# Output projection in single fp32 products instead of three products of rounded halves

## The diff under test

The output projection multiplies mix and `w_out` as they are, in fp32, 8 products for each bank. The rounded values and the rests of both, the instructions that wrote them and their semaphores are gone; the last two blocks of mix are copied by ScalarE from PSUM to where the others lie. As slots 4, 5, 12 and 13 hold no halves of `w_out` any more, the order of the slots for the expert pieces is changed: four pieces (before: two) can be loaded before the projection begins.

```diff
-OUT_HI = (13, 5, 4, 12)
-TURN = (6, 14, 0, 4, 8, 10, 12, 2)
+TURN = (4, 6, 14, 12, 0, 8, 10, 2)
...
-    order += [("piece", 0), ("wout", 0), ("piece", 1), ("piece", 2)]
-    order += [("piece", m) for m in range(3, PIECES)]
+    order += [("piece", 0), ("piece", 1), ("wout", 0)]
+    order += [("piece", m) for m in range(2, PIECES)]
...
-        return 0, FREED[{6: ("w", 7), 14: ("w", 8), 0: "attention", 2: "logits"}.get(slot, "mix")]
+        return 0, FREED[{4: ("w", 5), 6: ("w", 7), 14: ("w", 8), 12: ("w", 8), 0: "attention", 2: "logits"}.get(slot, "mix")]
...
                         for number, k in enumerate(MIX_ORDER):
-                            if t == 0 and n == 0 and k % 2 == 0:
-                                pe.wait_ge(wout_lo_ready, at(lay, 4, number // 2 + 1))
...
+                            if t == 0 and n == 0:
+                                if k % 2 == 0:
+                                    loaded(pe, lay, "wout", k // 2)
...
-                            ins = mm(B(name)[:, :], mix_hi[:, k, rows], hi, start=(number == 0), stop=False)
+                            ins = mm(B(name)[:, :], mix[:, k, rows], wout[k // 2][:, k % 2, cols],
+                                     start=(number == 0), stop=(number == 7))
                             if t == 0 and n == 0 and number == 0:
                                 ins.then_inc(freed, 1)
-                            mm(B(name)[:, :], mix_hi[:, k, rows], lo, start=False, stop=False)
-                            ins = mm(B(name)[:, :], mix_lo[:, k, rows], hi, start=False, stop=(number == 7))
                         ins.then_inc(fullsem(name), 1)
...
-                wout_lower(0)
...
-                wout_lower(1)
...
                     a_norm(i)
-                    if i in (2, 7):
-                        wout_lower(2 + i // 7)
-                    if i in (4, 5, 8):
-                        mix_lower((4, 5, 8).index(i))
-                for j in range(2):
-                    mix_low(("YA", j), YA + j, 1 + j)
...
-                    if n < 2:
-                        wout_high(n)
...
-                    if i in (0, 4):
-                        wout_high(2 + i // 4)
-                    if i == 1:
-                        ac.wait_ge(yc_ready, at(lay, 2, 2))
-                        mix_higher(0)
...
                     if i == 11:
-                        mix_high(("YA", 0), YA)
+                        copy_out(("YA", 0), mix[:, YA])
-                mix_high(("YA", 1), YA + 1)
+                copy_out(("YA", 1), mix[:, YA + 1])
```

More of the change, by code:

```diff
@@ L191, in trunk @@
                 nc.sbuf_tensor("w_lo_last", [P, 3, SLOT], F32R) as w_lo_last, \
-                nc.sbuf_tensor("wout_lo", [P, X_HI_SLOT - IN_SLOTS, SLOT], F32R) as wout_lo, \
+                nc.sbuf_tensor("wout_raw", [P, X_HI_SLOT - IN_SLOTS, SLOT], F32R), \
                 nc.sbuf_tensor("x_hi", [P, KD, S], F32R) as x_hi, \
@@ L204, in trunk @@
         X = sb("X", [P, NT, D])
-        with nc.sbuf_tensor("x_lo", [P, KD, S], F32R) as x_lo, \
-                nc.sbuf_tensor("mix_lo", [P, 8, S], F32R) as mix_lo:
+        with nc.sbuf_tensor("x_lo", [P, KD, S], F32R) as x_lo:
             pass
@@ L211, in trunk @@
         slot_i = sb("slot_i", [P, PAIRS], I32)
-        x_hi_flat = x_hi[:].rearrange("p k s -> p (k s)")
         w_lo = [part[:, n] for part, size in ((w_lo_first, 4), (w_lo_middle, 2), (w_lo_last, 3)) for n in range(size)]
[L216 to L220, removed]
+        wout = [ring[:, n].rearrange("p (c f) -> p c f", c=2) for n in OUT_RAW]
         ident = cst[:, IDENT:IDENT + P]
@@ L306, in trunk @@
             sem(n) for n in ("x_hi_ready", "w_hi_ready", "w_lo0_ready", "w_lo_ready", "w_last_ready"))
-        wout_hi_ready, wout_lo_ready, mix_hi_ready, split_hi, split_ready = (
-            sem(n) for n in ("wout_hi_ready", "wout_lo_ready", "mix_hi_ready", "split_hi", "split_ready"))
         small_ready = sem("small_ready")
@@ L411, in _ @@
                     else:
-                        if n == 2:
+                        if n == TURN.index(0):
                             sp.dma_start(ln1_gb, ln1[lay].partition_broadcast(P)).then_inc(ln1_in, 16)
@@ L713, in _ @@
                         for number, k in enumerate(MIX_ORDER):
-                            if t == 0 and n == 0 and k % 2 == 0:
-                                pe.wait_ge(wout_lo_ready, at(lay, 4, number // 2 + 1))
[L716 to L720, removed]
+                            if t == 0 and n == 0:
+                                if k % 2 == 0:
+                                    loaded(pe, lay, "wout", k // 2)
+                                if k == YC:
+                                    pe.wait_ge(yc_ready, at(lay, 2, 2))
+                                if k == YD:
+                                    read_out(pe, ("YD", NT - 1), lay)
+                                if k in (YB, YB + 1):
+                                    read_out(pe, ("in", SC_B + k - YB), lay)
+                                if k in (YA, YA + 1):
+                                    read_out(pe, ("YA", k - YA), lay)
                             rows, cols = slice(t * P, (t + 1) * P), slice(n * 512, (n + 1) * 512)
-                            hi, lo = (a[k // 2].rearrange("p (c f) -> p c f", c=2)[:, k % 2, cols]
-                                      for a in (wout_hi, wout_low))
-                            ins = mm(B(name)[:, :], mix_hi[:, k, rows], hi, start=(number == 0), stop=False)
+                            ins = mm(B(name)[:, :], mix[:, k, rows], wout[k // 2][:, k % 2, cols],
+                                     start=(number == 0), stop=(number == 7))
                             if t == 0 and n == 0 and number == 0:
                                 ins.then_inc(freed, 1)
-                            mm(B(name)[:, :], mix_hi[:, k, rows], lo, start=False, stop=False)
-                            ins = mm(B(name)[:, :], mix_lo[:, k, rows], hi, start=False, stop=(number == 7))
                         ins.then_inc(fullsem(name), 1)
@@ L1056, in w_lower_last @@
                         .then_inc(w_last_ready, 1)
[L1058 to L1068, removed]
                 def short_conv():
@@ L1166, in _ @@
                 a_max(2)
[L1168 to L1172, removed]
                 for i in range(NT * MLA_H):
@@ L1442, in a_turned @@
                     act(pt_a[:, i % 4], B(("TA", i))[:, :], ACT.Copy).then_inc(freesem(("TA", i)), 1)
[L1444 to L1452, removed]
                 r = slice(NOPE, QK)
@@ L1481, in _ @@
                 nc.scalar.preload_act_table_set("exp_and_others")
-                def mix_higher(n):
-                    for k in MIX_ORDER[2 * n:2 * n + 2]:
-                        act(mix_hi[:, k], mix[:, k], ACT.Copy).then_inc(split_hi, 1)
                 for n in range(NT):
```

## The computation

```python
for l in range(DEPTH):
    proj = x @ w_in[l]
    ...
    mix = jnp.concatenate([y_a, y_b, y_c, y_d], axis=-1) @ w_out[l]
    x = layer_norm(DEEPNORM_ALPHA * x + mix, ln1_g[l], ln1_b[l])
    moe = expert_choice_moe(x, w_router[l], b_router[l], w_gate[l], w_up[l], w_down[l])
    x = layer_norm(DEEPNORM_ALPHA * x + moe, ln2_g[l], ln2_b[l])
```

## The kernel as it stood

| | |
|---|---|
| median of 3 runs | 1551.42 us (1551.14 to 1551.48) |
| profiled execution, its own time / span | 1553.28 us / 1551.3 us |
| busy PE, DVE, ACT | 1378.7, 491.4, 299.6 us |
| mean granted TensorE clock | 0.971 |
| read from HBM | 451.18 MB |

### Profiler output for the unedited kernel

The page is one execution under the profiler, slowest core; times in us unless marked ns, Lnnn a source line. Parts: engine busy times, 40 slices in busy tenths (PEclk is TensorE's granted clock), DMA queues, the critical chain, the costliest instruction groups (busy, mean ns, idle before and its releaser), DMA issues.

```text
span 1551.3 us, 14745 instructions
## 1 busy us (share of the span) xinstructions
PE 1378.7 (89%) x6044; PEld 683.3 (44%) x6044; DVE 491.4 (32%) x895; ACT 299.6 (19%) x515; POOL 129.1 (8%) x104
## 2 busy tenths in 40 slices
PE   6999899799998988889689998987999988889883
PEld 5666567333333323323277564763333333323331
DVE  5764654401110111100459367443101110101105
ACT  2435540100000000000143536120000000000000
POOL 1330001000000000000253100000000000000003
PEclk9999999799999999999999999989999999999997
DMA  9200332799999999999850012357999999999991
GB/s 383 92 1 1 136 137 82 302 415 428 428 427 428 426 427 428 428 428 429 340 211 0 1 55 96 149 204 288 430 427 426 427 429 426 427 428 428 428 422 62
DMA packets 42482, 462.62 MB, mean 298 GB/s; under 512 B 6704, under 2 KB 7344, under 8 KB 14000
## 3 DMA queue, kind: packets, MB, share of 16 engines
q1 hardware_dynamic: 32544, 434.72, 66.5%
q0 software_dynamic: 4032, 14.68, 2.5%
q10 hardware_dynamic: 5840, 12.29, 2.3%
HBM read 451.18 MB, written 10.49 MB: 298 GB/s over the span
## 4 chain that ended last, share of the span: by engine, by line
PE 62%; DMA 21%; DVE 8%; issue 4%; ACT 2%; POOL 2%; SPq 0%; POOLq 0%; ACTq 0%; DVEq 0%
DMA ring<-w_moe 20%; PE bank L799 18%; PE bank L820 10%; PE bank L482 10%; PE bank L772 7%; PE bank L724 2%; PE bank L728 2%; PE bank L727 2%; PE bank L435 2%; PE bank L544 1%; PE bank L623 1%; DVE X L1281 1%; PE bank L702 1%; DVE X L903 1%; PE bank L514 1%
## 5 line engine op out<-in xcount | busy, mean ns | idle before, releaser
L799 PE MATMUL bank<-ring,work 128*64 128x512 f32 x2048 | 448.7, 594 | 36.2 <-DMA ring<-w_moe 24.4
L799 PEld LDWEIGHTS bank<-ring,work 128*64 128x64 f32 x2048 | 166.4, 137 | 308.3 <-issue 245.2
L820 PE MATMUL bank<-ring,work 128*64 128x512 f32 x1024 | 231.2, 597 | 28.1 <-DMA ring<-w_moe 16.3
L1281 DVE TENSOR_TENSOR X<-X,bank 128x512 f32<-128x512 f32 x128 | 87.9, 687 | 314.2 <-PE bank L772 314.0
L1267 DVE TENSOR_TENSOR work<-work,bank 128x512 f32<-128x512 f32 x32 | 22.0, 688 | 498.6 <-PE bank L799 497.1
L820 PEld LDWEIGHTS bank<-ring,work 128*64 128x64 f32 x1024 | 77.0, 136 | 170.0 <-issue 143.1
L772 PE MATMUL bank<-work 128*128 128x512 f32 x256 | 125.5, 620 | 13.1 <-ACT work L1568 11.2
L1557 ACT ACTIVATE work<-bank 128x512 f32<-128x512 f32 x64 | 38.0, 597 | 358.7 <-PE bank L435 358.7
L482 PE MATMUL bank<-x_hi,w_hi 128*128 128x512 f32 x288 | 79.9, 422 | 6.7 <-ACT x_hi L1332 6.7
L772 PEld LDWEIGHTS bank<-work 128*128 128x128 f32 x256 | 40.7, 188 | 98.5 <-DVE X L1281 45.0
L997 DVE SCALAR_TENSOR_TENSOR bank<-X,par,bank 128x512 f32<-128x512 f32 x120 | 79.9, 750 | 0.9 <-DVE ring L971 0.9
(11 more groups left out here) (184 smaller groups left out, 1369.9 us busy)
## 6 DMA issues: line engine op xcount, KB each, us to landing
ring<-w_moe SPq DMA_DIRECT2D x192, 2048.0 KB, 29.4
ring<-w_in SPq DMA_DIRECT2D x18, 1024.0 KB, 17.2
ring<-w_out SPq DMA_DIRECT2D x8, 1024.0 KB, 23.6
out<-X POOLq DMA_DIRECT2D x12, 512.0 KB, 9.6
X<-out ACTq DMA_DIRECT2D x2, 2048.0 KB, 8.5
x_rows<-X ACTq DMA_DIRECT2D x8, 512.0 KB, 2.6
X<-x_in SPq DMA_DIRECT2D x4, 512.0 KB, 7.5
work<-ln SPq DMA_DIRECT2D x2, 1024.0 KB, 5.1
```

The costliest lines, as they stand in the source:

```text
L799: ins = mm(B((kind, pair, n))[64 * e:64 * e + 64, :], xsT[:, k, 64 * e:64 * e + 64], w[:, e, n * 512:(n + 1) * 512], start=(k == 0), stop= ...
L820: ins = mm(B(("O", pair, n))[64 * e:64 * e + 64, :], hidT[:, k, 64 * e:64 * e + 64], w[:, i, e], start=(k == 0), stop=(k == KD - 1))
L1281: nc.vector.tensor_tensor(X[:, t, cols], X[:, t, cols], B(name)[:, :], ALU.add)\
```

## A guess before measuring

TensorE was taken to set the pace in the output projection before the experts; 2 x (17.2 more for products - 3.5 given back) = 27.4 us on 1551.4 gave 1578.8, predicted as 1579 us, range 1571 to 1586.

## Measured

The edit cost 1.1% of the run time.

| | before | after |
|---|---|---|
| median of the runs | 1551.39 us (1551.14 to 1551.48) | 1568.51 us (1564.94 to 1571.33) |
| ratio, 95% interval | | 1.0109 (1.0087 to 1.0131) |
| profiled execution, its own time / span | 1553.28 / 1551.3 us | 1564.94 / 1563.1 us |
| busy PE, DVE, ACT | 1378.7, 491.4, 299.6 us | 1396.2, 465.0, 279.8 us |
| mean granted TensorE clock | 0.971 | 0.973 |

The kernel is 17 us slower (13.5 to 20.3 by the interval). One run of the kernel before among those of the experiments, 1663.64 us at a granted clock of 0.833, fell in a slower state of the chip and is left out of every ratio.

A forecast was written before the change was run, and what follows sets the result against it.

The forecast's parts named there:

- The price of a product: Output projection: a full fp32 product costs 0.955 us as in the scatter at L772, making each layer 17.2 us longer.
- The forecast's 61.2 us: Output projection: a bank of eight full fp32 products takes 7.65 us, a layer's eight banks 61.2 us instead of 44.0.
- The copies gave back: Attention before the projection: removing copies of halves on ScalarE and VectorE gives back 3 to 4 us per layer.
- three waits of TensorE for VectorE: Attention: TensorE waits 1.17, 0.70 and 0.60 us where copies stand in between; counted within the 3 to 4 us.
- The earlier loads: Expert weights: loading two of eight ring places earlier brings nothing, as the ring is full before the experts start.
- The strongest way to the other side: Output projection: a product costs one 0.48 us record, so 13 us less per layer, about 1518 us; chance of faster 0.04.

## Afterwards

### Why the prediction was wrong in size and right in direction

The kernel is slower because eight full fp32 products of 128x128 by 512 take longer than 24 products of rounded halves: 6.87 against 5.50 us for a bank, 10.9 us for the projection of a layer (50.37 to 61.24 us), 21.7 us in all. The copies that became needless give back about 5 us of it, read from the stages. Forecast were 27.4 us more, measured were 17.1 (13.5 to 20.3).

**The price of a product was read from the wrong place.** This is the step that failed. The forecast took 0.955 us for a full fp32 product from the scatter behind the experts (four products in 3.82 us), and so 17.2 us more for each layer; it is 0.859 us and 10.9 us. The scatter has two PSUM banks for its four products, so the third is not started until VectorE has read the first bank. The rows of TensorE's weight loads in the kernel before show it (the bracket is the load's idle time and what ended it):

```profile
345.89 0.30 PEld L772 LDWEIGHTS bank<-work 128*128 128x128 f32 x2 [0.81 <-issue]
346.43 0.19 PEld L772 LDWEIGHTS bank<-work 128*128 128x128 f32 x1 [0.24 <-issue]
346.86 0.19 PEld L772 LDWEIGHTS bank<-work 128*128 128x128 f32 x1 [0.24 <-issue]
347.80 0.30 PEld L772 LDWEIGHTS bank<-work 128*128 128x128 f32 x2 [0.75 <-DVE X L1281]
348.66 0.30 PEld L772 LDWEIGHTS bank<-work 128*128 128x128 f32 x2 [0.56 <-DVE X L1281]
```

A product has two loads. Where VectorE is not waited for they start 0.43 us apart (346.43, 346.86), which makes 0.86 us for a product. But two products take 1.91 us from 345.89 to 347.80, and two of the projection 1.72. The 0.19 us are, by these rows, the wait of the third product for its bank, and loads of weights that no earlier product hides, at the first and the third. That this is their whole cause was read from the rows and not tried by itself; the price without it was measured, in the changed kernel and with the products changed alone (projections of 61.2 us in both layers of both). The chain of waits of the kernel before had that price too, in a sum of two products in one bank, but only in the first of three such rows:

```profile
79.50 1.72 PE bank L514 x4
...
107.90 1.91 PE bank L514 x4
...
124.80 1.89 PE bank L514 x4
```

With 0.86 the same sum would have come to 2 x (11.0 - 3.5) = 15 us and 1566 us. The forecast's 61.2 us were meant for the eight banks of a layer alone, which take 8 x 6.87 = 55.0; that the projection as a stage, with the transposes and the router's products in between, takes 61.24 is chance.

Three products of rounded values take 3 x 0.229 = 0.687 us, one full product 0.859: the halves had already been the cheaper form. The Trainium skill, "FP8 and Floating Point Precision", section "TensorE Precision Notes", says that true FP32 takes four passes through the array. The times here fit that: a quarter of 0.859 us is 0.215, close to the 0.229 us of one product of rounded values. The passes themselves are not seen, as the profile shows two records for a product.

**The copies gave back 2.6 us a layer, not 3 to 4.** The forecast named three waits of TensorE for VectorE, 1.17, 0.70 and 0.60 us, and added some for the windowed attention before it. Without the copies the three waits are gone (with the products changed and the copies kept they stayed, at 1.18, 0.70 and 0.59 us), and at the full clock the latent attention goes from 39.66 to 37.04 us; one new wait of 0.38 us appears near its end. The windowed attention gives nothing: from the start of the input projection to the first scores of the latent attention a layer took 156.65 and 149.72 us before, 156.57 and 149.56 after. The 26 us that VectorE and the 20 us that ScalarE are less busy lie mostly off the path. By whole times the copies are worth somewhat more than these 5.2 us: with them gone alone the kernel took 1544.9 us against 1553.88 beside it, 5.4 to 11.7 us less. What the difference is stays open; a stretch at the lower clock is worth as much.

**The earlier loads bring nothing, as forecast.** With the old order of the ring put back into the changed kernel it took 1567.97 us, the changed kernel beside it 1566.77. The ring is full before the experts start, in the kernel before and with either order in the changed one: after the eighth piece the next load is issued only when the first experts have freed a place, at 310.09 us before (the experts start at 305.58), at 318.41 after (313.90), and at 316.96 with the old order put back (312.45). So a later start of the experts moves what follows: they begin at 313.90 us in place of 305.58 in layer 0, and the stage then takes 458 to 461 us in every trace.

**The strongest way to the other side does not hold.** It was that a full product costs one record of 0.48 us and not two, which would have made the kernel faster. The projection of a layer has 64 products and 128 records, as the row of the page after shows for both layers:

```profile
L717 PE MATMUL bank<-ring,work 128*128 128x512 f32 x256 | 112.4, 594 | 0.0
```

**What the sum leaves.** From the stages at the full clock 2 x (10.87 - 2.62) = 16.5 us, against 17.1 measured first and 12.6 (9.0 to 16.0) when the same kernel was run again, where the runs of the kernel before lie 10 us apart. The two halves of the change measured alone, 19 us more (13 to 25) with the products and 9 us less (5.4 to 11.7) without the copies, add up to 10 us, with a range wide enough for both. The two profiles differ by only 11.8 us. Of the missing 4.7 us, 2.0 lie in the attention of layer 1 (it fell from 42.90 to 38.28 us, by 4.6 in place of 2.6; the granted clock was 0.92 in the trace before and 0.96 after), and 2.5 in the expert stages (1.8 and 0.7 us), which the second trace of the changed kernel did not repeat (460.55 and 460.24 us).

### What to carry to other kernels

Take the price of an instruction from a place where nothing holds it up, and look at the rows of the weight loads before believing that a run of products without visible gaps is such a place. Here three products of rounded halves cost less TensorE time than one product of full fp32 (0.687 against 0.859 us); the single product only pays where the copies that make the halves are on the path by more than the difference, here 10.9 us a layer against 2.6. Loading further ahead is worth nothing where the ring is already full before its reader starts.

### What was not expected of the hardware

TensorE was at half its clock for a few us at the start of the latent attention in some layers and not in others, in kernels with the copies and without (a granted clock of 0.50 from 175.41 to 181.80 us with the products changed alone). At a mean granted clock of 1.00 the stage took 37.04 to 37.05 us without the copies, 38.28 at 0.96, 39.98 at 0.91; with them 39.66 at 1.00 and 42.90 at 0.92. Ahead of it TensorE had idled 1.8 us in a wait for VectorE, in layers that lost the clock and in layers that kept it:

```profile
175.62 1.96 PE L623 MATMUL bank<-ring 96*128 96x512 f32 x4 [1.78 <-DVE work L1049]
```

That is the kernel before in layer 0, which kept it; with the products changed alone the same wait of 1.77 us stood in the layer that lost it. What decides it these runs do not show. It is worth up to 3 us a layer, as much as the removal of the copies gave, so a difference of that size between two single traces says nothing.
